# Down projection of a feed-forward block with token rows as its result

## The edit

Each group's down product swaps the roles of its operands: the gated activations are the stationary side (128 tokens) and 512 columns of weights the moving side, so a bank holds 128 tokens by 512 features. The eight banks of a group come in two halves of four; inside a half the k tiles of one piece are run for one token tile after the other. The residual X is turned by TensorE in group 0 (32 transposes of 128x128, eight banks) and copied by ScalarE to x_tok. A row of gains is broadcast to all partitions by a DMA. In the last group ScalarE squares with a sum along the row, the second half's sum taking the first half's as its bias in Ln; VectorE multiplies by the gains and makes one operation per tile for the output. The ones matmul and the additions of squares at the end are gone. Host code lays out the weights and turns nothing back but the new order of the output.

```diff
--- before.py
+++ after.py
@@ -302,6 +302,11 @@
         om = tiles(ar(4096, 1024), 2)
         p3 = [tiles(ar(5120 + 512 * n, 512), 2) for n in range(4)]
         pt3 = [tiles(ar(7168 + 512 * n, 512), 2) for n in range(2)]
+        x_tok = tiles(ar(1536, 4096), KD)
+        gain_row = tiles(ar(5632, 1024), 2)
+        token_sq = small[:, 484:492]
+        token_bias = small[:, 492:496]
+        token_rstd = small[:, 496:500]
         probs = {"dsa": p1, "nsa": p2, "mem": p3}
         probsT = {"dsa": pt1, "nsa": pt2, "mem": pt3}
 
@@ -1189,12 +1194,54 @@
             linear_summed([((("fg", 0), 0), "fg_read"), ((("fg", 0), 1), "fg_read"),
                            ((("fu", 0), 0), "fu_read"), ((("fu", 0), 1), "fu_read")], by_tiles, hhi, hlo, "n4", "sum_n4",
                           added=True)
-            for g, nt in enumerate(FFN_TILES):
-                for m in range(0 if g else 2, nt, 2):
+            def x_turned(i):
+
+                half, T = divmod(i, ST)
+                o = open_bank(("x_tok", i), "x_tok")
+                for k in range(4):
+                    ins = pe.transpose(o[:, k * P:(k + 1) * P], X[:, 4 * half + k, T * P:(T + 1) * P], ident)
+                mark(ins, ("x_tok", i))
+
+            def down(g, nt):
+
+                first, total, waited = here["piece"] + 1, 2 * nt * 4, set()
+                for half in range(2):
+                    o = [open_bank((("fd", g), half * ST + T), "fd_read") for T in range(ST)]
+                    rows_at = {}
+                    for k in range(nt):
+                        rows_at.setdefault((half * nt + k) * 4 // PIECE, []).append(k)
+                    for piece, ks in rows_at.items():
+                        here["piece"] = first + piece
+                        slot = here["piece"] % SPLIT_SLOTS
+                        for T in range(ST):
+                            for k in ks:
+                                t = (half * nt + k) * 4 % PIECE
+                                if T == 0:
+                                    split_part(t // PART)
+                                    if half == 0:
+                                        pe.wait_ge(sem("lo"), SPLITS[f"ffn{g}"] + k + 1)
+                                ts = slice(T * P, (T + 1) * P)
+                                ins = three(o[T], ahi[:, k, ts], alo[:, k, ts],
+                                            whi[:, slot, t * P:t * P + 512], wlo[:, slot, t * P:t * P + 512],
+                                            k == 0, k == nt - 1)
+                            keys = [(("fd", g), half * ST + T)] if k == nt - 1 else []
+                            if T == ST - 1 and t + 4 == PIECE:
+                                piece_over(ins, *keys)
+                            elif keys:
+                                mark(ins, *keys)
+
+            for m in range(0, FFN_TILES[0], 2):
+                if m:
+                    linear(("fg", 0), range(m, m + 2), KD, hhi, hlo, 0, "fg_read")
+                    linear(("fu", 0), range(m, m + 2), KD, hhi, hlo, 0, "fu_read")
+                x_turned(m)
+                x_turned(m + 1)
+            down(0, FFN_TILES[0])
+            for g, nt in ((1, FFN_TILES[1]), (2, FFN_TILES[2])):
+                for m in range(0, nt, 2):
                     linear(("fg", g), range(m, m + 2), KD, hhi, hlo, 0, "fg_read")
                     linear(("fu", g), range(m, m + 2), KD, hhi, hlo, 0, "fu_read")
-                linear(("fd", g), range(KD), nt, ahi, alo, 0, "fd_read", f"ffn{g}")
-            norm_product("sum_fd", KD)
+                down(g, nt)
             assert here["piece"] + 1 == KIND.count("split") == len(piece_end), (here, KIND.count("split"), len(piece_end))
 
         def bank(key, w=512):
@@ -1721,10 +1768,23 @@
                         hi_of(f"ffn{g}", m + i, ahi[:, m + i, :], ready=("gated", n + 1),
                               free=(("fd", g - 1), 7) if g else None)
                         n += 1
-            for k in range(KD):
-                act.wait_ge(sem("fd_read"), 2 * KD + k + 1)
-                square_for("sum_fd", k, Y[:, k, :])
-            rstd_of("sum_fd", D, slot=2)
+                    for i in (m, m + 1):
+                        if g == 0:
+                            evacuate(("x_tok", i), x_tok[:, i, :], "x_tok")
+            log_exp_table()
+            for i in range(KD):
+                act.wait_ge(sem("fd_read"), 2 * KD + i + 1)
+                run(nc.scalar.activation(sq[i % 2], Y[:, i, :], ACT.Square, accum_out=token_sq[:, i:i + 1]),
+                    "ln_log", True)
+                if i == ST - 1:
+                    run(nc.scalar.activation(token_bias, token_sq[:, 0:ST], ACT.Identity, bias=eps, scale=1.0 / D),
+                        "ln_log", True)
+                if i >= ST:
+                    T = i - ST
+                    r = token_rstd[:, T:T + 1]
+                    run(nc.scalar.activation(r, token_sq[:, i:i + 1], ACT.Ln, bias=token_bias[:, T:T + 1], scale=1.0 / D),
+                        "ln_log", True)
+                    run(nc.scalar.activation(r, r, ACT.Exp, scale=-0.5), "ln_rstd")
 
 
         @block.vector
@@ -2521,16 +2581,32 @@
                             ffn_lo(m + i - 1)
                 ffn_lo(nt - 1)
                 if g == len(FFN_TILES) - 1:
-                    run(V.memset(small[:, 360:361], 0.0), "rstd_used")
-                for k in range(KD):
-                    finished(dve, (("fd", g), k))
+                    break
+                for i in range(KD):
+                    finished(dve, (("fd", g), i))
                     if g == 0:
-                        run(V.tensor_copy(Y[:, k, :], bank((("fd", g), k))), "fd_read")
+                        run(V.tensor_copy(Y[:, i, :], bank((("fd", g), i))), "fd_read")
                     else:
-                        run(V.tensor_tensor(Y[:, k, :], bank((("fd", g), k)), Y[:, k, :], ALU.add), "fd_read")
-                    if g == len(FFN_TILES) - 1:
-                        add_squares_behind("sum_fd", k)
-            residual(5, "res5")
+                        run(V.tensor_tensor(Y[:, i, :], bank((("fd", g), i)), Y[:, i, :], ALU.add), "fd_read")
+
+            def gained(i):
+                return X[:, i, :]
+
+            def token_out(T):
+                dve.wait_ge(sem("ln_rstd"), T + 2)
+                for i in (T, ST + T):
+                    run(V.scalar_tensor_tensor(x_tok[:, i, :], gained(i), token_rstd[:, T:T + 1], x_tok[:, i, :],
+                                               op0=ALU.mult, op1=ALU.add), "out_ready")
+
+            dve.wait_ge(sem("x_tok"), KD)
+            dve.wait_ge(sem("gain_in"), 16)
+            for i in range(KD):
+                finished(dve, (("fd", 2), i))
+                run(V.tensor_tensor(Y[:, i, :], bank((("fd", 2), i)), Y[:, i, :], ALU.add), "fd_read")
+                run(V.tensor_tensor(gained(i), Y[:, i, :], gain_row[:, i // ST, :], ALU.mult))
+                if i > ST:
+                    token_out(i - ST - 1)
+            token_out(ST - 1)
 
 
         @block.gpsimd
@@ -2574,6 +2650,7 @@
             sp.dma_start(cols[:, :], cols_d).then_inc(sem("cols_in"), 16)
             used = {"mod": 0, "split": 0}
             slot_free = []
+            first_of_group1 = NPIECES - dict(STREAM)["ffn1"] - dict(STREAM)["ffn2"]
             for i, kind in enumerate(KIND):
                 if i == RAW_SLOTS:
                     sp.dma_start(con[:, 0:2 * P], const_d[:, 0:2 * P]).then_inc(sem("const_in"), 16)
@@ -2582,7 +2659,7 @@
                     sp.dma_start(Yf[0:33, 2048:2060], relT).then_inc(sem("tables_in"), 16)
                     sp.dma_start(Yf[0:33, 2060:2060 + VEC], onehot).then_inc(sem("tables_in"), 16)
                     sp.dma_start(con[:, 2 * P:], const_d[:, 2 * P:]).then_inc(sem("masks_in"), 16)
-                    sp.dma_start(rows, rows_d.partition_broadcast(P)).then_inc(sem("rows_in"), 16)
+                    sp.dma_start(rows, rows_d[0:NROW].partition_broadcast(P)).then_inc(sem("rows_in"), 16)
                     sp.dma_start(wsm[:, :, :], wsT).then_inc(sem("ws_in"), 16)
                     sp.dma_start(g2, gate2_d).then_inc(sem("gate2_in"), 16)
                     sp.dma_start(router, router_d).then_inc(sem("router_in"), 16)
@@ -2598,10 +2675,14 @@
                     source = stream[at[r] + (MOE_AT + moe_piece(r, j))]
                 else:
                     source = stream[i]
+                if i == first_of_group1:
+                    sp.wait_ge(sem("fg_read"), 1)
+                    sp.dma_start(gain_row, rows_d[NROW:NROW + D].partition_broadcast(P)).then_inc(sem("gain_in"), 16)
                 sp.dma_start(raw[:, i % RAW_SLOTS, :], source).then_inc(sem(f"raw_in{i % RAW_SLOTS}"), 16)
-            for k in range(KD):
-                sp.wait_ge(sem("res5"), k + 1)
-                sp.dma_start(out[:, k, :], X[:, k, :]).then_inc(sem("out_written"), 16)
+            for n in range(KD):
+                T, half = divmod(n, 2)
```

(10 more changed lines are left out.)

## What the kernel has to compute

```python
def rmsnorm(x, g):
    y = xf * lax.rsqrt(jnp.mean(xf * xf, axis=-1, keepdims=True) + RMS_EPS)
    return (y * g.astype(jnp.float32)).astype(x.dtype)

def swiglu(h, wg, wu, wd):
    return (jax.nn.silu(h @ wg) * (h @ wu)) @ wd

def second_block(x, mem, ...):
    ...
    h = swiglu(rmsnorm(x, norms[l, 4]), ffn_wg[l], ffn_wu[l], ffn_wd[l])
    x = x + rmsnorm(h, norms[l, 5])
    return x
```

## Where the time went without the edit

| what | value |
|---|---|
| time, median of 3 runs | 1809.18 us (1805.06 to 1810.7) |
| profiled execution, its time | 1808.28 us |
| profiled execution, its span | 1806.5 us |
| TensorE matmul busy | 1643.3 us (91% of the span) |
| GpSimd busy | 1005.9 us (56%) |
| VectorE busy | 933.8 us (52%) |
| ScalarE busy | 490.9 us (27%) |

### One profiled run, no edit

How to read it: one execution, slowest core, us unless ns; L and a number is a source line. 1 busy time by engine, 2 the same in 40 slices (tenths; PEclk the granted TensorE clock), 3 DMA queues, 4 the chain that set the end, 5 groups by cost and what they waited for, 6 DMA issues and landing times. The chain is left out here.

```text
span 1806.5 us, 20751 instructions
## 1 busy us (share of the span) xinstructions
PE 1643.3 (91%) x7768; PEld 1294.3 (72%) x7768; DVE 933.8 (52%) x1446; ACT 490.9 (27%) x929; POOL 1005.9 (56%) x945
## 2 busy tenths in 40 slices
PE   4999999997899879999997989999897899999995
PEld 2778888776677567778786777666574688888884
DVE  7684656696853452224455824776365643132134
ACT  2211431324231211114443512433445420010011
POOL 2857665574536356748871455132373187777771
PEclk9999999998999889999998999999899899999998
DMA  9354413231112043234543641101121022222221
GB/s 356 140 210 187 169 70 112 99 105 70 70 70 71 1 163 128 93 125 162 194 150 140 233 128 71 48 26 46 70 74 67 24 100 110 94 93 94 93 70 47
DMA packets 32695, 197.55 MB, mean 109 GB/s; under 512 B 3735, under 2 KB 7591, under 8 KB 10964
## 3 DMA queue, kind: packets, MB, share of 16 engines
q1 hardware_dynamic: 26040, 179.57, 27.4%
q10 hardware_dynamic: 5836, 14.03, 2.3%
q0 software_dynamic: 720, 2.62, 0.4%
HBM read 190.90 MB, written 7.66 MB: 110 GB/s over the span
## 5 line engine op out<-in xcount | busy, mean ns | idle before, releaser
L2560 POOL TENSOR_TENSOR b_wlo<-b_raw,b_whi 128x512 fp32r<-128x512 f32 x516 | 700.0, 1363 | 71.1 <-ACT b_whi L1546 35.6
L2554 POOL TENSOR_SCALAR b_whi<-b_raw 128x512 fp32r<-128x512 f32 x420 | 311.5, 742 | 693.9 <-PE ps L444 567.5
L442 PE MATMUL ps<-b_hhi,b_whi 128*128 128x512 f32 (+1 forms) x1112 | 446.2, 401 | 26.5 <-POOL b_wlo L2560 10.0
L443 PE MATMUL ps<-b_hlo,b_whi 128*128 128x512 f32 (+1 forms) x1112 | 437.6, 394 | 0.0
L444 PE MATMUL ps<-b_hhi,b_wlo 128*128 128x512 f32 (+1 forms) x1112 | 437.1, 393 | 0.0
L442 PEld LDWEIGHTS ps<-b_hhi,b_whi 128*128 128x128 f32 x1112 | 212.3, 191 | 88.1 <-issue 37.1
L444 PEld LDWEIGHTS ps<-b_hhi,b_wlo 128*128 128x128 f32 x1112 | 212.4, 191 | 45.2
L443 PEld LDWEIGHTS ps<-b_hlo,b_whi 128*128 128x128 f32 x1112 | 212.4, 191 | 43.0 <-issue 1.2
L442 PE MATMUL ps<-b_ahi,b_whi 128*128 128x512 f32 x432 | 177.7, 411 | 16.4 <-ACT b_arena L1292 9.5
L444 PE MATMUL ps<-b_ahi,b_wlo 128*128 128x512 f32 x432 | 172.2, 399 | 0.0
L443 PE MATMUL ps<-b_alo,b_whi 128*128 128x512 f32 x432 | 172.1, 398 | 0.0
(11 more groups left out here) (344 smaller groups left out, 2067.0 us busy)
## 6 DMA issues: line engine op xcount, KB each, us to landing
b_raw<-in_stream SPq DMA_DIRECT2D x165, 1024.0 KB, 4.8
bias_near<-bias_vectors ACTq DMA_DIRECT2D x1, 2298.0 KB
b_x<-in_xT SPq DMA_DIRECT2D x1, 2048.0 KB, 13.7
b_x<-in_xT ACTq DMA_DIRECT2D x1, 2048.0 KB, 7.8
h_tokens<-b_y ACTq DMA_DIRECT2D x1, 2048.0 KB, 11.7
b_arena<-in_cw ACTq DMA_DIRECT2D x1, 2048.0 KB, 7.3
out<-b_x SPq DMA_DIRECT2D x8, 256.0 KB, 2.0
bias_compressed<-bias_vectors ACTq DMA_DIRECT2D x1, 1024.0 KB
```

Of the source, the lines that this page charges most:

```text
L442: pe.matmul(o, ahi_, bhi_, start=start, stop=False)
L443: pe.matmul(o, ahi_, blo_, start=False, stop=False)
L2554: nc.gpsimd.tensor_scalar(whi[:, s, c], raw[:, r, c], 1.0, 1.0, ALU.mult, ALU.mult)\
L2560: nc.gpsimd.tensor_tensor(wlo[:, s, c], raw[:, r, c], whi[:, s, c].bitcast(F32), ALU.subtract)\
```

## Measured

Run time stayed within half a per cent, down by 0.39%.

The changed kernel takes 1804.71 us (median of nine runs; one disturbed run is left out of the ratio) against 1809.18 us before. The ratio is 0.9961 with an interval from 0.9946 to 0.9976: 7 us faster, give or take 3. The two medians alone are 4.5 us apart, which is at the edge of that interval. The profiled execution of the change took 1804.68 us, its span is 1802.9 us at a mean granted clock of 0.957 (before 1806.5 us, 0.958).

What follows compares the result with a forecast made beforehand. TensorE was taken to bound the whole feed-forward stretch. The terms -13.3 - 3 + 7.4 + 1.5 + 1.9 were summed as -5.5 to -6.5 us, giving 1803.2 us, range 1798.5 to 1807.5.

Steps and rivals of the forecast that it cites:

- The tail: From the last matmul's end to the span's end: 21.1 us before, forecast 7.8 us after, 13.3 less.
- The steady cost of the products: Down product: as many matmuls as before, three per k tile and output bank, so its steady cost does not move.
- The slow case: Transposes cost 0.42 us each (13.5 us), each of 11 down pieces waits 1 us for GpSimd: 1819 us; slower: chance 0.06.
- The wait of TensorE ahead of the second turned bank: Group 0: the bank needs the first gate bank read after the norm, 2.8 us, 0.9 covered by transposes: 1.9 more.
- The transposes: Group 0: 32 transposes start 0.23 us apart, 7.4 us on TensorE's path, perhaps 1.5 us more for eight changes to products.
- The wait for the last low halves: TensorE's wait, 3.2 us in all, mostly goes as late k tiles come after 10.9 us of other work: 3 less.
- the two likeliest outcomes: Whole kernel's time: faster by over 0.3%, chance 0.54; within 0.3%, chance 0.40.

## Review

### Why the prediction was right, and where three of its terms were not

**The main cause.** The kernel became 7 us faster (ratio 0.9961, 0.9946 to 0.9976; the medians are 4.5 us apart) because the time behind the last matmul fell from 21.1 to 8.2 us. In the kernel before, the last matmul ends at 1785.4 us, the first operation of the residual starts at 1791.9 (one square, two additions of squares, a ones matmul of 2.03 us, Ln and Exp of a whole tile), 16 operations take until 1804.0 and the store until 1806.5. In the changed kernel the last matmul ends at 1794.7, VectorE makes six operations until 1800.0 and the store ends at 1802.9. The shorter tail comes from the token rows and not from the swapped product: with the down products swapped alone, and the old tail kept, the kernel took 1810.12 us against 1810.32 for the kernel before beside it (ratio 1.0002, 0.9991 to 1.0013) and its tail was 20.4 us.

Nor does it come mostly from outputs made between the last banks: with all eight output operations moved behind the last bank the tail was 10.7 us, so these give 2.5 of the 12.9 us. The other 10.4 have two parts. About 5.0 us is the shorter way from the last matmul to the first operation of the residual (1.6 us for 6.5), since the sum over partitions and the Ln and Exp of a whole tile are gone. Of this about 1.0 us is the low clock at which the old ones matmul happened to run: it took 2.03 us at a granted clock of 0.54, and 1.02 us earlier in the same trace at 1.00. Another 5.8 us is that eight operations stand behind the norm's factor and not 16 (6.3 us for 12.1). With one factor per token row, one operation multiplies by it and adds the residual; the eight products with the gains were put ahead of it, and seven of them run while TensorE still multiplies. No run put these products at the end, and none shortened the tail while keeping the old layout, so token rows are shown to be a way to the shorter tail, not the only one.

**The tail, forecast at 13.3 us less, was right.** It measured 12.9 us less. The forecast had VectorE 0.6 us late at the last bank, 4.6 us of its work and 2.5 us to the end; the trace has 0.7, 4.6 and 2.9.

**The steady cost of the products, forecast as unchanged, was right.** The first two down products take 43.52 us each before, and 43.64 and 43.52 after. The slow case had transposes at 0.42 us each and, as a piece of weights is now wanted whole within 2.7 us, 1 us of waiting for GpSimd at each of 11 pieces. It was given as 1819 us, while these two terms on top of 1803.2 make about 1820. Neither came true: in the waits of the changed kernel TensorE never waits for GpSimd from 1445 us on, and the transposes start 0.10 us apart.

**The wait of TensorE ahead of the second turned bank, forecast at 1.9 us, was right in size, by luck in part, and it had a follower that the forecast did not have.** The wait was 1.8 us of idle time in the trace, 2.1 by the starts of the instructions. The forecast took 2.8 us from the end of the ones matmul over Ln and Exp to a VectorE read, less 0.9 for one bank of transposes. The end of the kernel before shows 2.1 us for the first (from the start of Ln at 1790.56 to the end of VectorE's operation at 1792.68), and in the changed kernel it was 2.2 us, of which the first bank covered 0.4. Both parts were too high by about half a microsecond, and their difference hid it. From 1.5 us after the wait on the granted clock was 0.50 for 3.4 us, and matmuls of 512 columns started about 0.42 us apart, not 0.23, which cost another 1.7 us (96 products in 23.55 us, 21.89 without it). It went with the wait: with the first four turned banks made after the second pair of gate and up tiles the kernel took 1800.86 us, the clock stayed at 1.00 where it had been 0.50, and the stretch from the ones matmul on was 3.6 us shorter, 351.0 for 354.6 us. Transposes alone did not bring it: behind 16 of them in a row, with no wait ahead, that run's granted clock was 1.00. And a wait without transposes beside it had the same follower in the kernel before: 2.57 us between plain products at 1351 us, then 0.50 from 0.6 us after it on. No variant kept the wait of 1.8 us without the transposes beside it, so whether they add to it at that length stays open.

**The transposes, forecast at 7.4 us and 1.5 us for the changes between them and the products, were over-sized.** Eight of them take 0.79 us, 0.10 each, so 3.2 us in all, and some 0.5 us more ahead of the first down product. The products behind them take some 0.4 us more. The forecast's 0.23 us each came from the starts of four transposes early in the kernel before, at 147.5 us. A window of that kernel shows what their starts could not tell, the granted clock there. Below it stand the same four transposes and their window in the trace of the changed kernel:

```profile
147.00:149.00 2.00, 2.00 (x7) 1.42 (x7) 1.23 (x4) 0.00 (x0) 1.92 (x3) 0.50 0.04 8
...
144.26 0.66 PE L620 MATMUL ps<-b_con,b_arena 128*128 128x128 f32 x4
...
144.20:145.00 0.80, 0.80 (x7) 0.70 (x7) 0.69 (x2) 0.00 (x0) 0.80 (x1) 1.00 1.04 440
```

In the kernel before they ran at half the clock and took 0.76 us up to the next product; at a clock of 1.00 they took 0.42. Without any transposes the kernel took 1798.26 us and the stretch 346.8 us, 7.8 less than with them, of which 3.6 is the wait and the low clock behind it: 4.2 us for turning itself, not 8.9.

**The wait for the last low halves, forecast at 3 us less, was over-sized too.** The forecast took TensorE's waits for VectorE's low halves as 3.2 us in all, summed from 1380 us on. Of these, 2.6 us lie ahead of the feed-forward layer, at a product that the change leaves alone. In the layer it was 0.6 us of idle time, and the third down product became 1.2 us shorter (34.0 to 32.8 us). The same 2.6 us are still there after the change.

**How the sum came out.** The forecast time was 1803.2 us, the measured one 1804.71. Forecast: -13.3 - 3 + 8.9 + 1.9 = -5.5 us. The stated time is the old one less 6.0, the middle between this and a -6.5 for which no term is given. Measured from the ones matmul on: -12.9 for the tail, -1.2 for the wait, +4.2 for turning, +3.6 for the bank that comes too early and its low clock, -6.3 us. The terms for the transposes (4.7 us too much), for the low halves (1.8 too much) and the missing low clock (1.7) pulled in different ways: 4.7 us against 3.5. So that the total came within 1 us of the traces is in part luck. The interval of the ratio (2.4 to 5.4 thousandths faster) also reaches over the border of 0.3% between the two likeliest outcomes named in the forecast, so the times do not say firmly which of the two came.

### What to carry to other kernels

Where the last step of a kernel is a norm over features, let the last product give rows of tokens: the sum runs along the free dimension, the factor is one column per tile, and no cross-partition matmul stands behind the last product; here the tail went from 21.1 to 8.2 us. Multiply by what does not need the norm's factor (the gains) while TensorE still works, so that one operation per tile is left behind the factor. Count what turning the residual costs, too: 7.8 us where it stood, some 4.2 us where it makes no wait. Small side work for TensorE goes where its output bank is already free: the same eight transposes cost 0.79 us behind running products and brought 2.1 us of waiting and 1.7 us lost to the low clock when their bank waited for a norm. Before a duration is carried from one place of a trace to another, look at the granted clock at the place it comes from, and split a row of waits by stretch.

### What the runs showed of the hardware

- At a granted clock of 1.00 fp32 transposes of 128x128 start 0.10 us apart (8 in 0.79 us, 16 in 1.66 us with the change to the next product); at 0.50 four started 0.23 us apart.
- After a wait TensorE's clock can fall, and it can fall with a delay. A wait of 1.8 us between two groups of four transposes was followed, 1.5 us after TensorE went on, by 3.4 us at the lower clock. The same happened at the same place in the run with all outputs last, where eight matmuls start 0.41 to 0.43 us apart from 1455.56 us on; not in the runs with the turned banks later or left out, where that wait is missing. In the kernel before, 2.57 us of waiting between plain products were followed 0.6 us later by 3.1 us at 0.50, and the 3.10 us ahead of the last ones matmul by a clock of 0.54 during it. A wait of 0.57 us at 1754.8 us was not followed by it: the clock was 1.00 from there to 1760 us.
- VectorE's product of two tiles in SBUF with an SBUF result takes 0.69 us at the end and 1.65 us while GpSimd splits weights. Two rows of the changed kernel show it, which are one instruction at two times:

```profile
1778.71 1.65 DVE L2606 TENSOR_TENSOR b_x<-b_y,b_arena 128x512 f32<-128x512 f32 x1
...
1787.40 0.69 DVE L2606 TENSOR_TENSOR b_x<-b_y,b_arena 128x512 f32<-128x512 f32 x1
```

GpSimd's last split ends at 1782.23 us, so it runs beside the first and is idle beside the second and in the tail. No run took GpSimd's work away alone, so that it is the cause is read from the two rows and was not tested.
